# Norm squares added in pairs on GpSimd before TensorE's sum, and an earlier load of sample state, in a two-layer streaming encoder

### Which function is being tuned?

```python
D_MODEL, SEQ, DEPTH, DEC_SEQ, D_FF = 1024, 2048, 2, 32, 2816
def rmsnorm(x, g):
    xf = x.astype(jnp.float32)
    y = xf * lax.rsqrt(jnp.mean(xf * xf, axis=-1, keepdims=True) + NORM_EPS)
    return (y * g.astype(jnp.float32)).astype(x.dtype)

def trunk_layer(x, lp, pos0, past):
    h = rmsnorm(x, lp['g_mix'])
    z = h @ lp['w_in']                       # (B, T, 2048)
    ...                                      # attention, gated conv, gMLP, pooling on parts of z
    x = x + jnp.concatenate([o_attn, o_conv, o_gmlp, o_pool], axis=-1) @ lp['w_out']
    up = rmsnorm(x, lp['g_ffn']) @ lp['w_up']
    up, ffn_state = causal_dwconv(up, ffn_past, lp['ffn_conv_w'])
    gate, val = jnp.split(up, 2, axis=-1)
    x = x + (jax.nn.silu(gate) * val) @ lp['w_down']
```

### Which lines change?

The squares of a norm are written in f32 into the memory of the normed output (`hn`, free at that point), four slots in turn; GpSimd adds two and two into the bf16 tile that the matmul with the ones reads, so four matmuls instead of eight make the sum. The input and sample-state loads no longer wait for unit 0's transposes; the first mixer weights now wait for four of these transposes. The constant columns (`colt`) and the norm row table (`bct`) are loaded later. In the scheduler's estimates, wide VectorE work of M stages that does not read PSUM counts 1.35 times as long.

```diff
+                if n >= 200 and not psum and S.stage and S.stage[0] == "M":
+                    d *= 1.35
...
-            setup_load("colt", colt[:], colt_d)
...
-                setup_load("bct", bct[:], bc_d)
...
-                    S.dma("pool", lambda e: e.dma_start(out=t[:, 0:n], in_=src[idx]), semk, writes=[key], nbytes=n * 128 * 4, after=gate if kind != "m" or fs >= 0 else ())
+                    S.dma("pool", lambda e: e.dma_start(out=t[:, 0:n], in_=src[idx]), semk, writes=[key], nbytes=n * 128 * 4, after=gate if kind != "m" or fs >= 0 else gate0)
...
-                for c in range(8):
+                hv = hn[:].bitcast(F32)
+                for p_ in range(4):
+                    fv = []
+                    for z in range(2):
+                        i = 2 * (p_ % 2) + z
+                        v, vk = hv[:, 2 * i:2 * i + 2, :].rearrange("p a b -> p (a b)"), [(hk, 2 * i), (hk, 2 * i + 1)]
+                        A(v[:, 0:tw], xT[:, 2 * p_ + z, 0:tw], AF.Square, XK(xk, 2 * p_ + z), vk, tw)
+                        fv.append((v, vk))
                     si = ring("sq", 2)
-                    A(sq[si][:, 0:tw], xT[:, c, 0:tw], AF.Square, XK(xk, c), [("sq", si)], tw)
-                    MMS([(b[:, 0:tw], ones_bf[:, :], sq[si][:, 0:tw], c == 0, c == 7)], [("sq", si), "ones"], [bk], mmdur(tw))
+                    PTT(sq[si][:, 0:tw], fv[0][0][:, 0:tw], fv[1][0][:, 0:tw], ALU.add, fv[0][1] + fv[1][1], [("sq", si)], tw)
+                    MMS([(b[:, 0:tw], ones_bf[:, :], sq[si][:, 0:tw], p_ == 0, p_ == 3)], [("sq", si), "ones"], [bk], mmdur(tw))
...
-                              f"d_io{si}", writes=[sk], nbytes=nt * 2048, after=gate)
+                              f"d_io{si}", writes=[sk], nbytes=nt * 2048)
...
+                            if un["i"] == 0 and tb == 1 and half == 1:
+                                gate0.append(len(S.ops) - 1)
...
-                    if not cnt.get("setup"):
-                        cnt["setup"] = 1
-                        late_setup()
...
+                if not cnt.get("setup"):
+                    cnt["setup"] = 1
+                    S.dma("sp", lambda e: e.dma_start(out=colt[:], in_=colt_d), "d_colt", writes=["colt"], nbytes=188000)
+                    V(lambda e: e.tensor_scalar(out=sv_[:, :, 1], in0=sv_[:, :, 0], scalar1=-1.0, scalar2=None, op0=ALU.mult), ["colt"], ["colt"], 8, "ts")
+                    late_setup()
...
-                        S.dma("sp", lambda e, si=si: e.dma_start(out=io[si][:, 0:512], in_=st_m[l]), f"d_io{si}", writes=[("io", si)], nbytes=262144, after=gate)
+                        S.dma("sp", lambda e, si=si: e.dma_start(out=io[si][:, 0:512], in_=st_m[l]), f"d_io{si}", writes=[("io", si)], nbytes=262144)
...
+                    if cnt["setup"] == 1:
+                        cnt["setup"] = 2
+                        S.dma("sp", lambda e: e.dma_start(out=bct[:], in_=bc_d), "d_bct", writes=["bct"], nbytes=1048576, after=(len(S.ops) - 1,))
```

More of the change, by code:

```diff
@@ L550, in emit @@
             gate = []
+            gate0 = []
             def ring(name, n):
@@ L614, in emit @@
             sv_ = colt[:, C_IND:C_IND + 16].rearrange("p (a b) -> p a b", b=2)
-            V(lambda e: e.tensor_scalar(out=sv_[:, :, 1], in0=sv_[:, :, 0], scalar1=-1.0, scalar2=None, op0=ALU.mult), ["colt"], ["colt"], 8, "ts")
             def late_setup():
-                setup_load("bct", bct[:], bc_d)
                 setup_load("tsc", tsc[:], tab_s[0])
@@ L740, in stage_M @@
                     load_unit(un)
-                    if not cnt.get("setup"):
-                        cnt["setup"] = 1
-                        late_setup()
[L744 to L754, removed]
+                for sg in segs:
+                    if not sg["s"]:
+                        t0, n, c0 = sg["t0"], sg["n"], sg["c0"]
+                        S.dma("sp", lambda e, t0=t0, n=n: e.dma_start(out=tabc[:, 0:n], in_=tab_p[0][:, t0:t0 + n]), "d_tabc", writes=["tabc"], nbytes=n * 512, after=gate)
+                        S.dma("sp", lambda e, t0=t0, n=n: e.dma_start(out=tabs[:, 0:n], in_=tab_p[1][:, t0:t0 + n]), "d_tabs", writes=["tabs"], nbytes=n * 512, after=gate)
+                if not cnt.get("setup"):
[3 more added lines that the diff above has]
+                    late_setup()
                 for sg in segs:
```

### What does the profiler show before the change?

One profiled execution on the slowest core, in us unless ns is written; L12 is line 12 of the kernel. 1 busy time (PEld: TensorE's weight loads), 2 busy tenths in 40 slices (PEclk: granted clock), 3 DMA queues, 4 the chain that ended last, 5 costly groups with the idle time before them and its releaser, 6 DMA issues.

```text
span 3101.3 us, 56698 instructions; the slowest of 8 cores (3086.7 to 3101.3 us)
## 1 busy us (share of the span) xinstructions
PE 2867.9 (92%) x15356; PEld 1326.5 (43%) x15356; DVE 2049.9 (66%) x4480; ACT 1730.5 (56%) x3486; POOL 1324.4 (43%) x1481
## 2 busy tenths in 40 slices
PE   4688999999999999999998999999999999999997
PEld 2344444444444444444444444444444444444443
DVE  3676576775765857586575866667576675858663
ACT  2475464663755547475554746556474645747462
POOL 1276163562543516264351534525163351626352
PEclk8899999999999999999999999999999999999999
DMA  8587846887545444444544534444454544444443
GB/s 195 146 190 177 206 133 156 196 195 198 181 137 171 136 138 150 136 144 131 170 138 138 161 122 143 146 133 137 143 170 135 167 136 138 136 145 135 133 150 117
DMA packets 157020, 473.95 MB, mean 153 GB/s; under 512 B 17880, under 2 KB 20390, under 8 KB 156582
## 3 DMA queue, kind: packets, MB, share of 16 engines
q1 hardware_dynamic: 141990, 422.74, 42.6%
q0 software_dynamic: 14720, 47.59, 9.8%
HBM read 452.71 MB, written 65.12 MB: 167 GB/s over the span
## 4 chain that ended last, share of the span: by engine, by line
PE 63%; DVE 15%; issue 9%; ACT 5%; DMA 4%; POOL 2%; DVEq 0%; SPq 0%; ACTq 0%; POOLq 0%
PE psb L598 62%; DVE cc L586 5%; DVE hnM L586 2%; DMA y_p<-scr 2%; ACT cc L575 1%; ACT L575 1%; DVE scr L586 1%; DVE hnF L586 1%; POOL cc L589 1%; ACT ct L575 1%; DVE scr L583 1%; DMA io<-st_m 1%; PE psb L717 1%; DVE Pn L1003 1%; POOL act L589 1%
## 5 line engine op out<-in xcount | busy, mean ns | idle before, releaser
L598 PE MATMUL psb<-hnF,wsF 128*128 128x512 bf16 x5632 | 1300.9, 382 | 50.8 <-DVE fhalo L592 17.7
L586 DVE SCALAR_TENSOR_TENSOR cc<-psb,coltS,cc 128x510 f32<-128x510 f32 (+3 forms) x1188 | 802.2, 690 | 284.6 <-ACT ct L575 128.6
L598 PEld LDWEIGHTS psb<-hnF,wsF 128*128 128x128 bf16 x5632 | 541.5, 98 | 725.7 <-issue 134.4
L575 ACT ACTIVATE cc<-psb,coltS 128x512 f32<-128x512 f32 (+1 forms) x792 | 495.7, 641 | 311.1 <-PE psb L598 298.0
L598 PE MATMUL psb<-act,wsF 128*128 128x512 bf16 x2816 | 650.6, 381 | 10.4 <-DMA wsF<-wd 2.1
L589 POOL TENSOR_TENSOR cc<-cc,ct 128x511 f32<-128x511 f32 (+1 forms) x396 | 474.9, 1199 | 284.6 <-DVE fhalo L592 92.8
L589 POOL TENSOR_TENSOR act<-cc 128x512 bf16<-128x512 f32 x352 | 470.8, 1342 | 132.5 <-ACT cc L575 77.5
L598 PE MATMUL psb<-hnM,wsM 128*128 128x512 bf16 x1616 | 391.3, 387 | 32.0 <-DVE hnM L586 19.2
L589 POOL TENSOR_TENSOR cc<-cc,hcon 128x4 f32<-128x4 f32 x264 | 57.9, 219 | 848.2 <-DVE fhalo L592 611.8
L598 PEld LDWEIGHTS psb<-act,wsF 128*128 128x128 bf16 x2816 | 264.3, 98 | 325.9 <-issue 36.6
L583 DVE TENSOR_TENSOR xT<-psb,xT 128x512 f32<-128x512 f32 (+1 forms) x288 | 180.3, 634 | 328.9 <-PE psb L598 320.1
(11 more groups left out here) (168 smaller groups left out, 2426.1 us busy)
## 6 DMA issues: line engine op xcount, KB each, us to landing
wsF<-im_u SPq DMA_DIRECT2D x308, 512.0 KB, 3.6
wsM<-im_m SPq DMA_DIRECT2D x168, 512.0 KB, 3.7
wsF<-im_d SPq DMA_DIRECT2D x224, 352.0 KB, 3.0
wsF<-wu POOLq DMA_DIRECT2D x44, 512.0 KB, 8.8
im_u<-wsF SPq DMA_DIRECT2D x44, 512.0 KB, 7.1
y_p<-scr SPq DMA_DIRECT2D x64, 256.0 KB, 3.2
io<-x_p SPq DMA_DIRECT2D x56, 256.0 KB, 4.7
wsF<-wd POOLq DMA_DIRECT2D x32, 352.0 KB, 7.4
```

The lines of the kernel that those rows point to most:

```text
L575: S.op("act", lambda e: e.activation(out=out, in_=in_, func=func, **kw), reads=reads, writes=writes, dur=d, tset=tset)
L586: V(lambda e: e.scalar_tensor_tensor(out=out, in0=in0, scalar=scalar, in1=in1, op0=op0, op1=op1), reads, writes, n, "stt", psum)
L598: ins = e.matmul(o, lhsT=l_, rhs=r_, start=st, stop=sp_)
```

### How fast was the old version?

| | before |
|---|---|
| time, median of 3 runs | 3110.3 us (3103.07 to 3111.13) |
| profiled execution: its own time, its span | 3102.8 us, 3101.3 us |
| TensorE busy | 2867.9 us (92%) |
| VectorE busy | 2049.9 us (66%) |
| ScalarE busy | 1730.5 us (56%) |
| GpSimd busy | 1324.4 us (43%) |
| granted TensorE clock, mean of each core | 0.976 to 0.980 |

### What did the forecast say?

The prediction took TensorE to bound the kernel between 160 and 3060 us. From 3110 us it took 27 for matmuls, added 10 for GpSimd additions and took 10 for earlier loads: 3083 us, range 3060 to 3108 us.

### Did it help?

The kernel now needs 1.7% less time.

| | before | after |
|---|---|---|
| time, median | 3107.1 us (4 runs) | 3056.4 us (4 runs) |
| ratio to before, 95% interval | | 0.9833 [0.9814, 0.9851] |
| profiled execution: its own time, its span | 3102.8 us, 3101.3 us | 3055.1 us, 3053.5 us |
| TensorE busy, matmuls | 2867.9 us, 15356 | 2835.5 us, 15212 |
| GpSimd busy | 1324.4 us | 1491.7 us |

The account below looks back on a forecast made before the run.

Parts of the forecast that it names:

- the sum, 3110 - 27 + 10 - 10 = 3083 us: Whole kernel: 27 us off for matmuls, 10 us back for GpSimd additions, 10 us off for earlier start loads.
- 128 x 0.215 = 27 us: Norms on TensorE: four of eight sum matmuls go, 128 wide ones at 0.215 us each, so 27 us leave.
- Some 10 us, as given back: GpSimd's additions in the norms: a quarter of 32 x 1.34 us delays the kernel, the rest running under other units' matmuls.
- almost whole, if nothing new is waited for: TensorE between 160 and 3060 us: work removed there comes off the end almost whole, unless new waits arise.
- I count 10 of the 20 us: Kernel start: earlier issue frees the 19.95 us sample-state wait, but weight tiles still fill transfers, so 10 us gained.
- The way to the other side: Wide norms show additions in full and GpSimd's queue holds back act: 86 us against 37, near 3159 us; slower, chance 0.13.
- the two terms of the forecast that pulled down: Removed sum matmuls on TensorE, 27 us, and the earlier sample-state load at the start, 10 us.
- the one that pulled up: GpSimd's new additions of squares in the norms, some 10 us given back.

### Why was the prediction right in direction and too small?

The step that failed is the sum, 3110 - 27 + 10 - 10 = 3083 us against 3056.4 us measured: it has terms for the matmuls, the additions and the loads, and none for the factor 1.35 on the planner's estimates of wide VectorE work that does not read PSUM, which is the main cause. The factor as the only change to the kernel before took 33 us off (ratio 0.9893 [0.9874, 0.9912]); the full change without it took nothing off that shows (0.9995 [0.9972, 1.0017]), against 0.9833 with it.

Why an estimate matters: every engine works through a fixed order that was planned from estimated durations. The code plans a normed block of 512 columns at 0.2 + 512/960 = 0.73 us and a rotary product at 0.67 us. With the factor left out of the full change, the trace has them at means of 1.04 and 0.96 us. The minimum, median and maximum there, from the tile view of hnM, beside the residual addition that reads PSUM, from the tile view of xT:

```profile
L587 DVE SCALAR_TENSOR_TENSOR hnM<-xT,coltS,rst x128: 737/746/1801, 33.1 to 2817.8; 128x512 bf16<-128x512 f32 x128
```

```profile
L584 DVE TENSOR_TENSOR xT<-psb,xT x288: 173/691/693, 123.0 to 3078.6; 128x512 f32<-128x512 f32 x135, 128x32 f32<-128x32 f32 x9
```

The PSUM reader never exceeds 693 ns; the multiply with its block and its factor row in SBUF mostly takes 746 ns and at times 1.8 us. The reading is that a plan that believes in 0.73 us puts TensorE's matmuls where their inputs aren't ready. The waits bear it out in the main. With the factor raised from none through 1.2 and 1.35 to 1.5, TensorE's waits for VectorE fell from 139 through 115 and 105 to 83 us a core, its waits for all from 227 through 222 and 194 to 188 us, and the time from 0.9995 through 0.9954 and 0.9833 to 0.9793. From none to 1.35 the mean span of the cores fell by 45 us: 33 us were waits, and 11 us less busy time for the same matmuls, for which no run shows the reason. The same factor on the PSUM readers, whose estimates were good, left 0.9972. Whether the plan gains by meeting the mean durations or by the slack that a longer estimate leaves was not separated: at 1.5 the plan's 1.10 us meets the blocks' measured 1.09 us, but exceeds the means of other work that it covers, and it was still faster.

Point by point:

- Halving the sum matmuls, eight to four a norm, was to take "128 x 0.215 = 27 us" off TensorE: about right. Issuing each of the remaining 144 twice, in an unchanged order, cost 23 us, with 11 us either way.
- "Some 10 us, as given back" for GpSimd's new additions of squares: probably too small. Cutting each addition from 512 columns to 8 made the kernel 19 us faster, also with 11 us either way. Part of that is a cost that the prediction didn't see: the additions also slow VectorE. The normed blocks of the F stages take at most 753 ns before, and up to 1903 ns with the additions, a mean of 840 in place of 747 ns.
- The two nearly cancel, 23 against 19 us, and without the factor the new norms and earlier loads together had no net worth that shows: on the cores with all matmul records TensorE's busy time fell by 23 us against before (2867.5 to 2844.4) and its idle time rose by 24 us (224.7 to 248.7). What TensorE no longer did was to come off "almost whole, if nothing new is waited for"; the additions were waited for. With the factor in the plan, new norms against old brought 13 us, with 11 us either way.
- At the start the chain of waits stood 19.95 us on the transfer of sample state, and "I count 10 of the 20 us" for loading it earlier: too much. Sample state left the chain, but TensorE then waited 9.3 us for the first normed blocks, which stood on VectorE behind a memset that waited for a transfer, and 7.1 us for the next unit's input; the first F stage began 3.4 us earlier. The earlier loads on top of the factor brought some 6 us, within the intervals.
- The way to the other side, every addition shown in full and act, the down projection's input that GpSimd also makes, held back as long again, 86 us: not seen; TensorE's waits for the sums were 22.7 us in the slowest core.

So the two terms of the forecast that pulled down were 37 us against some 26 to 29 measured, the one that pulled up 10 against 19, and the factor, 33 us alone and about 50 us beside the other parts, was missing. Without the factor, the forecast's 3083 us would have been missed by some 22 us on the slow side. That the direction came out right is therefore luck: the terms that were counted did not make the kernel faster by themselves.

### What carries over to other kernels?

Where a program orders its instructions ahead of time, read its duration estimates against the trace, by the shape of the work, before judging anything else: a line that only alters an estimate can be worth more than the work that a change removes. A matmul taken off a bound TensorE is worth its pace only as far as the work put in its place holds up no other engine; price that work by its own run. When two parts of a change come in one diff, each gets a term in the sum, the planner's constants too.

### What did the runs show of the hardware?

In these traces VectorE's work with two wide SBUF operands lengthens beside GpSimd's, and its residual addition, which reads PSUM, does not (at most 693 ns). The normed blocks of the F stages, whose tile view (minimum/median/maximum ns) reads before

```profile
L586 DVE SCALAR_TENSOR_TENSOR hnF<-xT,coltS,rst x128: 743/747/753, 147.5 to 2961.0; 128x512 bf16<-128x512 f32 x128
```

and after

```profile
L589 DVE SCALAR_TENSOR_TENSOR hnF<-xT,coltS,rst x128: 737/747/1903, 142.4 to 2912.2; 128x512 bf16<-128x512 f32 x128
```

went back to a maximum of 752 ns when GpSimd's additions were cut to 8 columns. The longest is 1903 - 747 = 1156 ns above the median, a little less than one addition of 1268 ns.

The Trainium skill, "SBUF — State Buffer", section "Who interferes with whom", says that a VectorE instruction with two SBUF inputs contends with a GpSimd instruction that reads SBUF, and one with at most one SBUF input outside the two-port modes does not. The traces agree: up to 1903 ns for the blocks with two wide SBUF operands, at most 693 ns for the residual addition with one operand in PSUM.
